# A decoder step on eight cores: the sample's state rows spread by DMA instead of by TensorE, and latent scores made for two heads at a time

## The diff under test

The broadcasts leave TensorE. `turn_rows` multiplies each set of four columns (the state-space keys and queries, the memory's keys, the memory's queries) by the identity, which turns them to rows, and puts the sets on partitions 0, 32 and 64 of one PSUM bank, early in the recurrence. VectorE copies them to SBUF (`turned`), SyncE stores them in DRAM (`rowscr`), and three transfers with a broadcast source bring them back on all 128 partitions (`state_rows`, in the place of the decay tiles, once those have been used). Both state updates read them there instead of in PSUM. Since `state_rows` takes in the place of the final gain too, that one is now loaded after the update of the second state in the last layer. In the page loop VectorE's updates and products change places: the prompt's product for the state-space part comes ahead of the loop, the division and the other product come earlier, the second update one page later.

`score_pair` makes the scores of latent heads 4 and 5, and then 6 and 7, at once: first the four products over 128 rows, then the four rotary ones, alternating between the two heads, hence between the halves of the partitions. The pairs are made after heads 2 and 4, where the single heads were made after heads 1 to 4, and the filler tiles are spread anew.

```diff
-FILL_HEADS = {3: (26, 3, 6), 5: (26, 6, 8), 7: (27, 0, 2)}
+FILL_HEADS = {1: (26, 2, 5), 3: (26, 5, 8), 5: (27, 0, 2), 7: (27, 2, 4)}
...
+        rowscr = nc.dram_tensor("rowscr", (3 * 32, P), F32, kind="Internal").ap()
...
+        turned = rows[0:2 * 32 + HEADS, 1920:2048]
+        state_rows = dec_all[:, :].rearrange("p (k n) -> p k n", k=3)
...
+            def save_state_rows(l):
+
+                sp.wait_ge(*tok_dve(l, 3))
+                sp.dma_start(rowscr[0:2 * 32 + HEADS], turned).then_inc(gs_saved.sem, 16)
...
                     load_gate_rows(emm, 12, 4, mt_in)
+                    save_state_rows(l)
                     sp.wait_ge(*pj_mm(l, IN_TILES))
                     load_cache()
+                if l == LAST:
+                    save_state_rows(l)
                 sp.wait_ge(*ry_mm(l, 12))
                 if l < LAST:
                     load_states(l)
-                else:
-                    for g in range(2):
-                        sp.dma_start(fin_g[g * GROUP:g * GROUP + OWN_N, :],
-                                     d["final_gain"][g].partition_broadcast(OWN_N)).then_inc(fin_in.sem, 16)
+                sp.wait_ge(*gs_saved(l, 64))
+                for k in range(3):
+                    sp.dma_start(state_rows[:, k, :], rowscr[32 * k:32 * k + HEADS].rearrange("h n -> (h n)").partition_broadcast(P)
+                                 ).then_inc(row_in.sem, 16)
                 sp.wait_ge(*fin_out(l, 3))
...
+            def score_pair(l, h):
+
+                pe.wait_ge(*s_max(l, h - 1))
+                out = [[ps[:, S_BANK[i % 3], q * 256:q * 256 + (q + 1) * P] for q in range(2)] for i in (h, h + 1)]
+                for e in range(2):
+                    for q in range(2):
+                        mm(out[e][q], qn[:, h + e - 4, q * P:(q + 1) * P], kn[:, h + e - 4, 0:(q + 1) * P], start=q == 0, stop=False)
+                for q in range(2):
+                    for e in range(2):
+                        r = slice(ROPE * e, ROPE * (e + 1))
+                        last = mm(out[e][q], QR[r, (h - 4) // 2, q * P:(q + 1) * P], QR[r, 2, 0:(q + 1) * P], start=False, stop=q == 1)
+                last.then_inc(s_mm.sem, 2)
...
-            def broadcast_rows(l, k):
-
-                if k == 1:
-                    pe.wait_ge(*nq_used(l, 1))
-                mlq_now = mlq_o[:, :, OWN:OWN_N] if l == LAST else mlq[:, :, SEQ:T]
-                for i in range(4):
-                    of = (xc[:, 4 + i, SEQ:T], mlk[:, i, SEQ:T], mlq_now[:, i, :])[k]
-                    last = mm(ps[:, 4 + k, i * P:(i + 1) * P], of.broadcast_to([P, P]), ident, start=True, stop=True)
-                last.then_inc(row_mm.sem, 1)
+            def turn_rows(l):
+
+                mlq_now = mlq_o[:, :, OWN] if l == LAST else mlq[:, :, SEQ]
+                for k, of in enumerate((xc[:, 4:8, SEQ], mlk[:, :, SEQ], mlq_now)):
+                    last = mm(ps[32 * k:32 * k + HEADS, 5, 0:P], of, ident, start=True, stop=True)
+                return last
...
-                    later(l, 26, 0, 3)
+                    later(l, 26, 0, 2)
...
-                        if h < 5:
-                            scores(l, h + 3)
+                        if h == 0:
+                            scores(l, 3)
+                        if h in (2, 4):
+                            score_pair(l, h + 2)
...
-                later(l, 27, 2, 5)
+                later(l, 27, 4, 6)
...
-                last.then_inc(tok_mm.sem, 1)
-                later(l, 27, 5)
+                turn_rows(l).then_inc(tok_mm.sem, 1)
+                later(l, 27, 6)
...
                     page_keys(l, j)
-                    if j < 3:
-                        broadcast_rows(l, j)
...
-                dve.wait_ge(*row_mm(l, 3 if s else 1))
+                if s == 0:
+                    dve.wait_ge(*row_in(l, 48))
                 for h in range(HEADS):
-                    row = ps[:, 4, h // 2 * P:h // 2 * P + P] if s == 0 else ps[:, 5, h * P:(h + 1) * P]
+                    row = state_rows[:, s, (h if s else h // 2) * P:][:, 0:P]
...
+                gate_prompt(l, 0)
                 dve.wait_ge(*nq_mm(l, 1))
...
+                    if j == 0 and l < LAST:
+                        divide(l)
                     if j == 2:
+                        gate_prompt(l, 8)
+                    if j == 3:
                         update(l, 1)
-                    if j == 3:
-                        if l < LAST:
-                            divide(l)
+                    if j == 4:
                         gated(l)
-                    if j == 4:
-                        gate_prompt(l, 8)
                     if j == TURN_AT + 1:
                         by_token_sample(l)
-                        gate_prompt(l, 0)
```

More of the change, by code:

```diff
@@ L375, in build @@
         seg_out, seg_exp, seg_w, ry_mm = (sig(f"rec_{x}", 12) for x in ("seg", "exp", "weights", "y"))
-        gs_saved, ac_in, nm_in, mt_in = sig("gate_rows_saved", 48), sig("acum_in", 16), sig("nmx_in", 16), sig("m_in", 16)
+        gs_saved, ac_in, nm_in, mt_in = sig("gate_and_state_rows_saved", 64), sig("acum_in", 16), sig("nmx_in", 16), sig("m_in", 16)
         ry_out, em_out = sig("rec_out", 8), sig("rec_emm", 4)
@@ L383, in build @@
         mk_in, mv_in, st_in, st_saved = sig("memk_in", 16), sig("memv_in", 16), sig("states_in", 32), sig("states_saved", 32, 32)
-        row_mm, mem_mm, rot_mm, nq_used = sig("row_mm", 3), sig("mem_mm", 4), sig("rotary_mm"), sig("nstate_q_used")
+        row_in, mem_mm, rot_mm = sig("state_rows_in", 48), sig("mem_mm", 4), sig("rotary_mm")
         mem_read, row_saved = sig("mem_read", 3), sig("row_saved", 3)
@@ L553, in _ @@
                 sp.dma_start(one("o_ns", l), par[:, C_N0:C_ST]).then_inc(saved.sem, 16)
+                if l == LAST:
+                    sp.wait_ge(*st_new(l, 1))
+                    for g in range(2):
+                        sp.dma_start(fin_g[g * GROUP:g * GROUP + OWN_N, :],
+                                     d["final_gain"][g].partition_broadcast(OWN_N)).then_inc(fin_in.sem, 16)
                 sp.wait_ge(*saved(l, 80))
@@ L824, in scores @@
             def scores(l, h):
-                x = h < 4
                 if h >= 3:
@@ L829, in scores @@
                 for q in range(2):
[L830 to L838, removed]
-                last.then_inc(s_mm.sem, 1)
+                    last = mm(ps[:, S_BANK[h % 3], q * 256:(q + 1) * 256], pt[:, XQ + h, q * P:(q + 1) * P], mkT[:, h, :],
+                              start=True, stop=True)
+                last.then_inc(s_mm.sem, 1)
+            def score_pair(l, h):
[9 more added lines that the diff above has]
+                last.then_inc(s_mm.sem, 2)
             def masked(l, item):
@@ L1372, in _ @@
                 for h in range(HEADS):
-                    last = mm(ps[:, 5, 384 + h * NB:384 + (h + 1) * NB], wvl[:, h, :], pt[:, 8 + h, SEQ:T],
-                              start=True, stop=True)
-                last.then_inc(tok_mm.sem, 1)
-                later(l, 27, 5)
+                    mm(ps[:, 5, 384 + h * NB:384 + (h + 1) * NB], wvl[:, h, :], pt[:, 8 + h, SEQ:T],
+                       start=True, stop=True)
+                turn_rows(l).then_inc(tok_mm.sem, 1)
+                later(l, 27, 6)
                 pe.wait_ge(*tok_dve(l, 2))
@@ L1627, in prompt_squares @@
                 y, n = (yo, OWN) if l == LAST else (xc, SEQ)
-                fn(nsq_last[1 - part][:, :, 0:n], y[:, 8 * (1 - part):8 * (1 - part) + 4, 0:n], ACT.Square,
-                   scale=((1 + part) * P) ** -0.5)
+                fn(nsq_last[part][:, :, 0:n], y[:, 8 * part:8 * part + 4, 0:n], ACT.Square, scale=((2 - part) * P) ** -0.5)
             def sample_squares(l):
@@ L1829, in _ @@
                         fn(attF[:, h % 2, 0:n], ps[:, 2 + h % 2, 0:n], ACT.Copy).then_inc(s_pt.sem, 1)
-                        if h == 5:
+                        if h == 4:
                             later_out(26)
@@ L1929, in _ @@
                            accum_out=mem_m[:, 2:3]).then_inc(row_saved.sem, 1)
-                    if j in (5, 6):
-                        prompt_squares(l, j - 5)
+                    if j in (3, 5):
+                        prompt_squares(l, j // 2 - 1)
                     if j == 7:
@@ L2032, in update @@
                 for h in range(HEADS):
-                    row = ps[:, 4, 256 + h // 2 * P:256 + h // 2 * P + P] if s == 0 else ps[:, 6, h * P:(h + 1) * P]
+                    row = state_rows[:, 2, h * P:(h + 1) * P] if s else state_rows[:, 0, 256 + h // 2 * P:256 + h // 2 * P + P]
                     last = product_sum((ysa if s == 0 else ysb)[:, 0, h:h + 1], st[:, h], row, dtmp[:, h * P:(h + 1) * P])
@@ L2620, in state_inputs @@
                     dve.wait_ge(*tok_mm(l, 7))
+                    copy(turned, ps[0:2 * 32 + HEADS, 5, 0:P])
                     tt(wv[:, :, :].rearrange("p b h -> p h b"), ps[:, 5, 384:384 + 4 * NB].rearrange("p (h b) -> p h b", h=4),
@@ L2679, in _ @@
```

(2 more changed lines are left out.)

## What the kernel has to compute

```python
# one step of the state-space state: h is (64 rows, 128 columns) for each of 8 heads, bc and cc are rows of 128
h_new = (jnp.exp(acum[:, -1])[..., None, None] * h
         + jnp.einsum('bjghp,bjgn->bghpn', w_end[..., None] * xc, bc))
y = (... + jnp.einsum('bign,bghpn->bighp', cc, h) * jnp.exp(acum)[..., None])

# one step of the matrix memory: c is (128, 128) for each of 4 heads, kc and qc are rows of 128
c_new = decay[..., None, None] * cmat + jnp.einsum('bshv,bshd->bhvd', w_end[..., None] * vc, kc)
num = (... + g_prev[..., None] * jnp.einsum('bhvd,bthd->bthv', cmat, qc))

# latent attention: a part of 128 features for each head, and a rotary part of 64 whose key all heads share
s = (jnp.einsum('bqhd,bkhd->bhqk', qn, k_nope)
     + jnp.einsum('bqhr,bkr->bhqk', qr, k_rope)).astype(jnp.float32) * scale
s = jnp.where(k_pos[None, None, None, :] <= qp[None, None, :, None], s, -jnp.inf)
p = jax.nn.softmax(s, axis=-1).astype(lat.dtype)
```

## Baseline

| | |
|---|---|
| median of 3 | 593.52 us (593.17 to 596.46) |
| the profiled execution | 592.37 us |
| span of its slowest core, core 5 | 590.5 us, granted clock 0.990 |
| spans of the eight cores | 579.0 to 590.5 us |
| PE busy | 567.2 us (96%), 3013 instructions |
| DVE busy | 237.9 us (40%), 706 instructions |
| ACT busy | 177.3 us (30%), 409 instructions |
| DMA moved | 103.08 MB, mean 175 GB/s |
| chain that ended last | PE 86%, ACT 5%, DMA 3%, DVE 3% |

### Profiler output for the unedited kernel

How to read it: one execution, slowest core, us unless ns; L and a number is a source line. 1 busy time by engine, 2 the same in 40 slices (tenths; PEclk the granted TensorE clock), 3 DMA queues, 4 the chain that set the end, 5 groups by cost and what they waited for, 6 DMA issues and landing times.

```text
span 590.5 us, 7919 instructions; the slowest of 8 cores (579.0 to 590.5 us)
## 1 busy us (share of the span) xinstructions
PE 567.2 (96%) x3013; PEld 435.2 (74%) x3013; DVE 237.9 (40%) x706; ACT 177.3 (30%) x409; POOL 143.9 (24%) x199
## 2 busy tenths in 40 slices
PE   4999999999999999999999999999999997998996
PEld 2888888758777778788787888888675554787842
DVE  2422386111114755554751123322485335425531
ACT  2011623021325533248460000011630353254520
POOL 1111114002215014203520112214510256315510
PEclk9999999999999999999999999999999998799999
DMA  8666695445325016535312545799899889982620
GB/s 187 218 185 193 169 315 168 147 143 174 127 79 181 20 36 165 177 108 176 101 44 71 149 137 162 209 304 275 226 305 269 278 265 235 317 264 62 234 98 10
DMA packets 31304, 103.08 MB, mean 175 GB/s; under 512 B 5614, under 2 KB 7966, under 8 KB 28962
## 3 DMA queue, kind: packets, MB, share of 16 engines
q0 software_dynamic: 20016, 71.32, 40.2%
q1 hardware_dynamic: 10630, 30.14, 16.5%
q10 hardware_dynamic: 620, 1.12, 0.5%
HBM read 97.43 MB, written 5.12 MB: 174 GB/s over the span
## 4 chain that ended last, share of the span: by engine, by line
PE 86%; ACT 5%; DMA 3%; DVE 3%; issue 2%; DVEq 1%; SPq 0%; ACTq 0%
PE ps L781 29%; PE ps L1490 10%; PE ps L878 7%; PE ps L1022 5%; PE ps L1046 5%; PE ps L817 3%; PE ps L743 3%; PE ps L1506 2%; PE ps L809 2%; PE ps L1087 2%; DMA ring<-in_weights 2%; DMA xT<-in_xT 2%; PE ps L758 1%; PE ps L1123 1%; PE ps L866 1%
## 5 line engine op out<-in xcount | busy, mean ns | idle before, releaser
L781 PE MATMUL ps<-uT,ring 128*128 128x257 f32 x768 | 174.7, 382 | 1.9 <-ACT pt L1705 0.9
L781 PEld LDWEIGHTS ps<-uT,ring 128*128 128x128 f32 x768 | 143.7, 190 | 27.5 <-issue 4.4
L569 POOL DMA_DIRECT2D ring<-in_weights x59 | 32.4, 549 | 253.2 <-PE ps L781 177.4
L878 PE MATMUL ps<-wk,lat 128*128 128x260 f32 (+1 forms) x256 | 60.5, 385 | 2.5 <-ACT QR L1621 1.6
L1490 PE MATMUL ps<-pt,ring 128*128 128x257 f32 x256 | 57.4, 382 | 0.4 <-DVE pt L2749 0.3
L878 PEld LDWEIGHTS ps<-wk,lat 128*128 128x128 f32 x256 | 47.2, 190 | 9.9 <-ACT QR L1621 1.8
L1490 PEld LDWEIGHTS ps<-pt,ring 128*128 128x128 f32 x256 | 47.9, 189 | 8.3 <-DVE pt L2749 0.7
L574 POOL DMA_INDIRECT lat<-in_lat,lat_rows x32 | 32.6, 1018 | 45.4 <-DMA o_n<-lat 22.1
L1580 ACT ACTIVATE scr<-ps,ones_and_eps 128x514 f32<-128x514 f32 (+5 forms) x16 | 11.7, 732 | 83.6 <-PE ps L789 44.5
L574 POOL DMA_INDIRECT lat<-in_latT,lat_rows x32 | 32.3, 1008 | 10.8 <-issue 9.4
L1691 ACT ACTIVATE pt<-ps 128x257 f32<-128x257 f32 x18 | 6.9, 382 | 88.1 <-PE ps L781 88.1
(11 more groups left out here) (518 smaller groups left out, 811.2 us busy)
## 6 DMA issues: line engine op xcount, KB each, us to landing
ring<-in_weights POOLq DMA_DIRECT2D x85, 512.0 KB
lat<-in_weights SPq DMA_DIRECT2D x8, 1024.0 KB, 7.1
pt<-in_weights POOLq DMA_DIRECT2D x13, 512.0 KB
xT<-in_weights POOLq DMA_DIRECT2D x11, 512.0 KB
lat<-in_memT SPq DMA_DIRECT2D x2, 1024.0 KB, 5.6
wsm<-in_wsm SPq DMA_DIRECT2D x2, 1024.0 KB, 10.3
states<-gatescr SPq DMA_DIRECT2D x2, 1024.0 KB, 10.0
lat<-in_weights POOLq DMA_DIRECT2D x2, 1024.0 KB
```

Source lines behind the costliest of these rows:

```text
L569: pool.dma_start(ring[:, at % 2, a * 1024:a * 1024 + wide], weights[:, a * 1024:a * 1024 + wide]).then_inc(slot_in[at % 2][a].sem, 16)
L781: last = mm(ps[:, bank, 0:T], w[:, k, :], u3[:, k, :], start=k == 0, stop=k == KT - 1)
L878: last = mm(ps[:, 2 * (j % KEY_SETS) + half, 0:260 - first], latT[:, j, c * P:(c + 1) * P], wk[:, 2 * c + half, first:260], start=c == 0, ...
```

## On the chip

Run time went up by 1.7%.

The changed kernel takes 603.17 us (median of 6 runs; the kernel before, beside it, 593.35 us). The ratio is 1.0173, with a 95% interval of 1.0128 to 1.0217: about 10 us slower, where 5.7 us faster was forecast. A ratio compares only the executions in which no die was slowed as a whole, while a median is over all of them, so the two need not agree. The spans of the profiled execution's cores go from 584.1 to 601.4 us.

A forecast was written before the change was run, and what follows sets the result against it. TensorE was taken to bound the kernel in the page loop and the scores; 3.3 us kept from the broadcasts plus 2.4 us from the score pairs made 5.7 us, so 593.5 would become 587.8 us, between 584.5 and 591.8.

The forecast's parts named there:

- TensorE bounds the kernel at both places: Page loop and attention scores: TensorE is busy almost the whole span, with next to no idle time, so its work sets the end.
- The broadcasts cost 5.3 us, their replacement 1.3 us, and 3.3 us of the difference are kept: Page loop, two layers: six broadcast groups give way to three small products a layer, leaving 4.0 us, of which 3.3 kept.
- Three transfers of 256 KB should land within that 10 us: Page loop: spread rows, asked for at about 266.1 us, land before VectorE first wants them at 276.56.
- The store that feeds the transfers: Before the page loop's row transfers: the forecast gave the store of the turned rows no time.
- A pair of heads has its scores in about 2.4 us instead of 4.0: Attention scores: alternating rotary products at 0.25 us each instead of 0.70 make a pair faster, 3.2 us for two pairs.
- Of the 3.2 us so saved, 2.4 us are kept: Attention: softmax already ends late once and pairs bunch its work, so 0.8 us of the scores' saving is given back.
- The rival named in the prediction: Page loop: rows land late with DMA full, VectorE stands some 4 us a layer, TensorE waits; 597 us, slower at 0.07.

## Review

### Why the prediction was wrong

**The main cause.** The kernel became 1.73% slower (about 10 us) because each layer now brings three rows of 2 KB back from DRAM on 128 partitions, and such a transfer, one 2 KB row read 128 times, holds the DMA engines far longer than its 256 KB suggest. Shown by changing the source alone: with 256 KB of distinct rows instead, and the rest of the changed kernel as it is, the ratio fell from 1.0173 to 1.0047. (The kernel with the repeated row and single scores, measured beside the same runs as this one, had 1.0184.) The traces have the link between. With the repeated row the 16 DMA engines were busy all the time between 278 and 282 us and moved 77 GB/s, and a packet of 2 KB took 418 to 427 ns (median); with distinct rows they moved 338 GB/s at a share of 0.92 between 274 and 278 us, and such a packet took 84 ns. The transfers landed 10.5 to 16.9 us after issue on the slowest core, against 7.0 to 8.8 us on that of the kernel with distinct rows. VectorE stood 10.1 to 16.5 us for them on each of the eight cores, against at most 5.0 us.

A second comparison points the same way, with a reservation. In a kernel where TensorE still made the rows and nobody read the transferred ones, the ratio was 1.0164 with the three transfers of a repeated row, 1.004 with three of distinct rows, and 0.9996 with none. The first of these was measured on another chip than the other two, each against the kernel before on its own chip.

**What makes this source slow** is not shown. That a row is repeated, or that the kernel itself wrote the tensor it reads, is not enough for it. The kernel before spreads rows of gates in the same way: `states<-gatescr` reads 8 KB of a DRAM tensor of its own making once for each of 128 partitions. Issued at 127.25 us it landed 8.2 us later, and in between the engines moved 408 GB/s. (Columns as in the windows above: the last three are granted clock, share and GB/s.)

```profile
131.00:133.00 2.00, 2.00 (x11) 1.73 (x10) 1.46 (x5) 0.00 (x0) 0.00 (x0) 1.00 1.00 408
```

A row of 2 KB in place of 8 KB, each fetched as one packet per partition, is a difference that is left; no run varies it.

**Step by step.**

- *TensorE bounds the kernel at both places, in the page loop and in the attention, so its own work sets the end.* True of the kernel before, where TensorE waited 2.4 us for key banks. It stopped being true with the change: TensorE did 8.0 us less (559.2 us busy after 567.2) and waited 12.4 us for key banks.
- *The broadcasts cost 5.3 us, their replacement 1.3 us, and 3.3 us of the difference are kept.* Right as work: four broadcasts stood 0.89 us in the page loop, and three pages now follow each other in 5.5 us without them. The three small products that replace them took 0.33 us in layer 1 (516.77 to 517.10 us), half of what was put down for a layer. But the 3.3 us put down as kept were not shown. With transfers of distinct rows, the kernel without broadcasts (1.0047) and the one with them (1.004, on the other chip) are equal within their intervals.
- *"Three transfers of 256 KB should land within that 10 us"*, the time between asking for the rows and VectorE's first use of them. This is the step that failed. The first was issued at 268.8 us and VectorE had the rows at 287.7 us in layer 0, 18.9 us later; it stood 7.45 us for them there and 9.05 us in layer 1. The term was judged by bytes and by the gap before first use, with no price for this kind of transfer, nor for the queue in front: the memory's keys and values and the two states, 1,536 KB together, were asked for in the 4 us before. The page of the kernel before had no clear warning. Its spread of 8 KB, 1,024 KB in all, shows a median of 10.0 us to landing, but `wsm<-in_wsm`, as large and of distinct rows, shows 10.3.
- *The store that feeds the transfers* was put at nothing; in layer 1 it was on the chain. It was issued at 522.14 us, and the spread that waits for it at 530.92 us, so nearly 9 us more lay on the chain before the 17 us of the spread.
- *A pair of heads has its scores in about 2.4 us instead of 4.0.* Right: 2.26 us. The rotary products of two heads, alternating between the halves of the rows, took 0.86 us for eight instructions. "Different row tiles write to different PSUM banks", says the Trainium skill, TensorEngine Tiling (Array Packing), Gotcha 1: PSUM Pressure; the pair does so. That it gains is what the trace shows; how much of it is due to the banks, and how much to the order of the products, no run here shows.
- *Of the 3.2 us so saved, 2.4 us are kept.* Not borne out: the waits for softmax rose from 0.6 to 4.1 us, more than the 3.4 us saved. A pair hands over both heads at once, and VectorE had nothing to scale for 3.1 us before it. With the pairs alone in the kernel before, the ratio was 1.0038 (0.9998 to 1.0078).

**The rival named in the prediction** was that the spread rows land late, VectorE stands some 4 us in each layer, the key banks stay full and TensorE waits, 597 us in all. The trace of the changed kernel shows just that chain, longer: VectorE stood 16.5 us and TensorE 12.4 us on the slowest core, and the time was 603 us. The rival put the delay down to full DMA engines; what filled them was the transfers themselves. That VectorE's wait is all that costs was my first theory after the result, and it does not hold: with the updates fed by TensorE again and the same transfers unread, the ratio stayed at 1.0164. There the loss took another form. ScalarE stood 6.8 to 12.3 us in layer 0's page loop for nothing that the profile names, on the four cores of one die, while the other die's median span was 583.4 us. Removing the wait did not remove the loss; giving the transfers distinct rows removed most of it.

**How the transfers reach work that doesn't read them** is shown in part. They keep all 16 DMA engines busy, so the saves of the prompt's states, issued behind them, land late, and the gathers of the cache by token that wait for those saves start at 288.87 us instead of 275.63 us (core 1 in both). Whether those gathers then held anything up is not shown. "Issuing engines are not separate DMA queues", the section of that name in the Trainium skill, DMA: Bandwidth & Descriptors, says that transfers from all engines run on the same 16 and interleave; the trace agrees: between 270 and 272 us of core 1, 45 packets of the queue that GpSimd fills and 39 of SyncE's started, at a share of the engines of 0.99.

**What stays open.** The 12 us of ScalarE in the kernel that doesn't read the transfers have no releaser in the profile, and TensorE too shows idle time put down to "issue" in the same stretch. Stands of this kind are also in kernels that lost little or nothing: 5.0 and 5.1 us on two cores of the kernel before, 8.2 to 10.4 us on three cores of the one with distinct rows (1.0047). So that they are the loss, where nobody reads the transfers, is argued only. The page of every kernel here lists small queues of the kind "instruction" (24 and 14 packets). The Trainium skill, Runtime: NRT & Kernel Launch, Instruction fetch mechanics, says that the sequencers load their instructions in blocks over DMA queues of their own. That a block came late is not what the trace shows: ScalarE's stand on core 1 lasted from 291.5 to 303.8 us, and the last packet of those queues before its end began at 287.5 us and took 1.9 us, the next began at 318.1 us. Why one die is hit and the other spared is open as well. How much of the changed kernel's loss is VectorE's wait and how much such stands is open too: its slowest core has 16.5 us of the first and 2.3 us of ScalarE's kind.

### What to carry to other kernels

Before moving a broadcast from an engine to DMA, time that very transfer, with its row length and its number of readers, in GB/s at the share of the DMA engines. Neither its bytes nor a broadcast of longer rows will do: 8 KB read 128 times moved 408 GB/s here, and 2 KB read 128 times 77 GB/s. And when a wait shows up on the chain, test it by taking away what makes it late as well as the wait; here a kernel without the wait was as slow as one with it. Work taken from the busiest engine is a gain only if what replaces it, and what shares its queues, is done by then; bunching two units of work saves on the engine that makes them and costs on the one that has to take them in turn.

### What the runs showed of the hardware

- A transfer whose source is one 2 KB row of DRAM, read for each of 128 partitions, ran at 67 to 77 GB/s with all DMA engines busy, where distinct rows at the same place ran at 338 and 374 GB/s. A source of 8 KB read for each of 128 partitions, earlier in the kernel before, ran at 408 GB/s.
- With such transfers of a 2 KB row, read by nobody, the ratio to the kernel before was 1.0164 on one chip, all but 1.7 us of it on one die; with none it was 0.9996 on another chip. ScalarE had stands of up to 12.3 us there that no semaphore in the profile explains; shorter ones, of 5.0 to 6.8 us, are also in kernels without transfers of a repeated 2 KB row, the kernel before among them.
- Eight instructions (four products) over 64 rows that alternate between the halves of the partitions, to two PSUM banks, took 0.86 us; the four products of two single heads took 2.1 us before (0.41 and 0.63 us for each head's two).
